# Expert weights of the first and the last pair handed over in smaller pieces

### Which function is being tuned?

```python
# for every expert e, over the tokens routed to it
h = silu(x @ w_exp_gate[e]) * (x @ w_exp_up[e])   # 2048 -> 256
y = h @ w_exp_down[e]                             # 256 -> 2048
```

### Which lines change?

For pair 1 the first half of gate and up weights is loaded as two quarters, the first of them once TensorE has done 4 of the 16 steps of pair 0; both report to `gu_landed0`, on which TensorE waits for the whole half. For the last pair the second half is issued as two quarters at the same instant, with a semaphore each, and TensorE waits for the last one only ahead of step 12. The last pair's down weights are issued as two halves of the columns, with a semaphore each, and TensorE waits for the second one only ahead of its third block of 512 columns. The counts of `gu_used` rise by one after the first quarter.

```diff
@@ -437,6 +437,11 @@
             gate, up = (a[f"w_exp_{x}"][0].rearrange("e (p k) n -> e p (k n)", p=P) for x in ("gate", "up"))
             down = a["w_exp_down"][0].rearrange("e (k p) n -> e p k n", p=P)
 
+            def load_quarter(i, h, w, q, sem):
+
+                part = slice(4 * CW * q, 4 * CW * (q + 1))
+                sp.dma_start(slot[:, 2 * h + w, part], (gate, up)[w][2 * i + h, :, part]).then_inc(S(sem), 16)
+
             def load_half(i, h, w, q):
 
                 part = slice(8 * CW * q, 8 * CW * (q + 1))
@@ -454,20 +459,36 @@
             load_dn(0, 0)
             sp.wait_ge(S("ssd_stored"), 16 * 4)
             load_dn(0, 1)
+            both = [(h, w) for h in range(2) for w in range(2)]
             for i in range(1, NPAIR):
                 for q in range(2):
-                    sp.wait_ge(S("gu_used"), 2 * i - 1 + q)
-                    for h in range(2):
-                        for w in range(2):
+                    if (i, q) == (1, 0):
+                        for quarter in range(2):
+                            sp.wait_ge(S("gu_used"), quarter + 1)
+                            for h, w in both:
+                                load_quarter(1, h, w, quarter, "gu_landed0")
+                    elif (i, q) == (NPAIR - 1, 1):
+                        sp.wait_ge(S("gu_used"), 2 * i + 1)
+                        for quarter, sem in ((2, "gu_landed1"), (3, "c_loaded")):
+                            for h, w in both:
+                                load_quarter(i, h, w, quarter, sem)
+                    else:
+                        sp.wait_ge(S("gu_used"), 2 * i + q)
+                        for h, w in both:
                             load_half(i, h, w, q)
                 sp.wait_ge(S("down_done"), 2 * i)
+                if i < NPAIR - 1:
+                    for h in range(2):
+                        load_dn(i, h)
+            for half, sem in ((0, "dn_landed"), (1, "par_loaded")):
+                cols = slice(1024 * half, 1024 * half + 1024)
                 for h in range(2):
-                    load_dn(i, h)
+                    sp.dma_start(dn[h][:, :, cols], down[2 * NPAIR - 2 + h, :, :, cols]).then_inc(S(sem), 16)
 
             gate, up = (a[f"w_exp_{x}"][0].rearrange("e (p k) n -> e p k n", p=P) for x in ("gate", "up"))
             sp.wait_ge(S("routed"), 6)
             with sp.If(sp.value_load(spill[0:1, :], min_val=0, max_val=2 * T) > 0):
-                sp.wait_ge(S("gu_used"), 2 * NPAIR)
+                sp.wait_ge(S("gu_used"), 2 * NPAIR + 1)
                 for j in range(3):
                     n = P if j < 2 else TS
                     sp.dma_start(h2_back[j][0:n, :], h2_dram[j * P:j * P + n]).then_inc(S("x_loaded"), 16)
@@ -929,7 +950,7 @@
             act.dma_start(h2_dram[TP:T], hn[0:TS, 2, :]).then_inc(S("h2_stored"), 16)
 
             for i in range(NPAIR):
-                act.wait_ge(S("gu_used"), 2 * i + 2)
+                act.wait_ge(S("gu_used"), 2 * i + 3)
                 if i:
                     act.wait_ge(S("act_ready"), i)
                 s.activation(sg, psum[:, 0, 0:CW], ACT.Silu).then_inc(S("gate_silu"), 1)
@@ -1456,13 +1477,17 @@
                 if i:
                     pe.wait_ge(S("act_ready"), i)
                 for k in range(KD):
-                    if k % 8 == 0:
-                        pe.wait_ge(S(f"gu_landed{k // 8}"), 64 * (i + 1))
+                    if k == 0:
+                        pe.wait_ge(S("gu_landed0"), 64 * (i + 1 + (i > 0)))
+                    if k == 8:
+                        pe.wait_ge(S("gu_landed1"), 64 * (i + 1))
+                    if k == 12 and i == NPAIR - 1:
+                        pe.wait_ge(S("c_loaded"), 32 + 64)
                     for h in range(2):
                         rows_ = slice(CAP * h, CAP * h + CAP)
                         last = mm(psum[rows_, 0, :].rearrange("p (w n) -> p w n", w=2), xe[i % 2][:, k, rows_],
                                   gate_up[h][:, :, k, :], start=(k == 0), stop=(k == KD - 1))
-                    if k % 8 == 7:
+                    if k % 8 == 7 or (i, k) == (0, 3):
                         last.then_inc(S("gu_used"), 1)
 
             def act_turn(i):
@@ -1479,6 +1504,8 @@
                 pe.wait_ge(S("dn_landed"), 32 * (i + 1))
                 pe.wait_ge(S("actT_ready"), i + 1)
                 for n in range(4):
+                    if n == 2 and i == NPAIR - 1:
+                        pe.wait_ge(S("par_loaded"), 16 * 17 + 32)
                     if i and n % 2 == 0:
                         pe.wait_ge(S("y_right" if n else "y_left"), i)
                     for f in range(2):
```

### What did one profiled run look like?

One profiled execution on the slowest core, in us unless ns is written; L12 is line 12 of the kernel. 1 busy time (PEld: TensorE's weight loads), 2 busy tenths in 40 slices (PEclk: granted clock), 3 DMA queues, 4 the chain that ended last, 5 costly groups with the idle time before them and its releaser, 6 DMA issues.

```text
span 1417.2 us, 14773 instructions
## 1 busy us (share of the span) xinstructions
PE 1186.0 (84%) x5922; PEld 641.6 (45%) x5922; DVE 517.5 (37%) x991; ACT 195.9 (14%) x319; POOL 260.9 (18%) x568
## 2 busy tenths in 40 slices
PE   4789999998998899989989868878878888877840
PEld 2345555654565565656657543323333333333310
DVE  2412476565454464435642362111112111111208
ACT  1302110100211311232210140000000000000003
POOL 4070188884000000011120000100000000010010
PEclk9899999999999899979999988998999999999975
DMA  9999477765766467432223446999999999999934
GB/s 338 374 351 366 144 272 261 273 228 195 236 232 227 142 234 262 154 95 89 90 75 119 152 160 235 418 421 420 412 416 397 405 402 411 402 410 400 420 155 133
DMA packets 140086, 387.02 MB, mean 273 GB/s; under 512 B 15211, under 2 KB 54501, under 8 KB 112558
## 3 DMA queue, kind: packets, MB, share of 16 engines
q1 hardware_dynamic: 132208, 361.91, 67.7%
q0 software_dynamic: 6528, 18.72, 3.8%
q10 hardware_dynamic: 1280, 5.42, 1.1%
HBM read 385.95 MB, written 23.13 MB: 289 GB/s over the span
## 4 chain that ended last, share of the span: by engine, by line
PE 47%; DMA 27%; DVE 9%; POOL 9%; SPq 3%; issue 3%; ACT 2%; POOLq 0%; DVEq 0%; ACTq 0%
DMA slot<-in_w_exp_up 22%; PE psum L1101 11%; PE psum L1463 11%; PE psum L1134 5%; PE psum L1388 5%; DMA slot<-in_w_ada 3%; PE psum L1000 3%; PE psum L1030 3%; POOL mem L558 1%; POOL sq L556 1%; POOL sq L559 1%; POOL mem L561 1%; POOL sq L560 1%; POOL sq L557 1%; SPq L443 1%
## 5 line engine op out<-in xcount | busy, mean ns | idle before, releaser
L1463 PE MATMUL psum<-slot,mem 128*64 128x512 f32 x1024 | 256.0, 659 | 66.8 <-DMA slot<-in_w_exp_up 65.9
L1101 PE MATMUL psum<-hT,slot 128*128 128x320 f32 (+1 forms) x1056 | 298.5, 442 | 0.0
L1101 PEld LDWEIGHTS psum<-hT,slot 128*128 128x128 f32 (+1 forms) x1056 | 199.0, 191 | 96.7 <-issue 21.5
L1463 PEld LDWEIGHTS psum<-slot,mem 128*64 128x64 f32 x1024 | 81.9, 151 | 232.0 <-issue 156.6
L2207 DVE TENSOR_TENSOR sq<-sq,psum 128x256 f32<-128x256 f32 x16 | 6.7, 422 | 328.1 <-ACT sq L935 328.1
L1487 PE MATMUL psum<-mem,sq 128*64 128x512 f32 x512 | 113.4, 595 | 8.3 <-issue 6.6
L1000 PE MATMUL psum<-slot,cT 128*8 128x512 f32 (+1 forms) x768 | 103.0, 647 | 20.7 <-DMA slot<-in_w_ada 20.7
L628 POOL DMA_INDIRECT moe_output<-mem,idx x16 | 16.2, 1010 | 481.8 <-ACT mem L939 481.8
L1134 PE MATMUL psum<-mem,slot 128*128 128x320 f32 x256 | 76.9, 458 | 0.0
L1388 PE MATMUL psum<-mem,slot 128*128 128x320 f32 x256 | 71.1, 441 | 5.4 <-DVE mem L2022 5.4
L1487 PEld LDWEIGHTS psum<-mem,sq 128*64 128x64 f32 x512 | 42.0, 137 | 69.5 <-issue 67.9
(11 more groups left out here) (448 smaller groups left out, 1259.7 us busy)
## 6 DMA issues: line engine op xcount, KB each, us to landing
slot<-in_w_ada SPq DMA_DIRECT2D x48, 2048.0 KB, 10.7
slot<-in_w_exp_gate SPq DMA_DIRECT2D x64, 1024.0 KB, 13.3
slot<-in_w_exp_up SPq DMA_DIRECT2D x64, 1024.0 KB, 16.4
mem<-in_w_exp_down SPq DMA_DIRECT2D x32, 2048.0 KB, 17.5
slot<-in_w_in SPq DMA_DIRECT2D x17, 2048.0 KB, 11.8
slot<-in_w_out SPq DMA_DIRECT2D x8, 2048.0 KB, 8.0
mem<-in_w_in SPq DMA_DIRECT2D x2, 2048.0 KB, 18.0
mem<-in_x_prompt ACTq DMA_DIRECT2D x1, 2048.0 KB, 12.1
```

The lines of the kernel that those rows point to most:

```text
L1101: last = mm(psum[0:wd, grp % 2, 0:T], w[:, k, q * P:q * P + wd], hT[:, k, :], start=(k == 0), stop=(k == KD - 1))
L1463: last = mm(psum[rows_, 0, :].rearrange("p (w n) -> p w n", w=2), xe[i % 2][:, k, rows_], gate_up[h][:, :, k, :], start=(k == 0), stop=(k ...
```

### How fast was the old version?

| what | before |
|---|---|
| median of the runs | 1426.47 us |
| the profiled execution's own time | 1419.03 us |
| its span | 1417.2 us |
| TensorE matmul busy | 1186.0 us (84%) |
| chain that ended last | PE 47%, DMA 27%, of it loads of up weights 22% |
| rate of all transfers, mean / in the expert stage | 273 / about 400 to 420 GB/s |
| first matmul of pair 0 | 859.17 us |
| first loads of pair 1: first half / second half issued | 866.29 / 873.16 us |
| down weights of pair 1 issued | 883.70 us |
| last half of gate and up weights issued | 1323.96 us |
| last down weights issued | 1334.46 us |
| last matmul of the experts ends | 1366.2 us |

### What happened to the run time?

About level: a run takes 0.3% less time than it did.

The changed kernel took 1421.51 us (median of 10 runs), the kernel before 1427.02 us in the runs beside it. The ratio is 0.997, with a 95% interval of 0.9957 to 0.9984: 4.3 us faster, 2.3 to 6.1 us by the interval. The two medians alone are 5.5 us apart.

The account below looks back on a forecast made before the run. The prediction took the expert stage to be bound by its loads. Start 2.5 us and end 4.6 us sum to about 7.1 us, less 0.6 us for shorter rows: 6.5 us, 1420.0 us, range 1416.0 to 1424.5.

Parts of the forecast that it names:

- The loads bound the expert stage: Expert stage from pair 2 on: the chain alternates loads and half a pair of matmuls; the DMA engines hardly pause.
- The start: Pair 1's first loads: 4 MB issued 3.5 us earlier, net gain about 2.5 us, kept because the stream stays saturated.
- The first gap that I expected: Behind the early 4 MB, from 874.2 to about 874.9 us: the stream pauses some 0.7 us before the next loads flow.
- another: Before the down weights: perhaps a second gap in the stream, as large as the first of some 0.7 us.
- The end: Last pair's second half in quarters: matmuls end near 1352.5 instead of 1357.15, 4.6 us; column halves keep down weights from holding.
- 0.6 us off for rows of half the length: Loads cut into shorter rows: may transfer a little slower, 0.6 us taken off the sum as an estimate.
- The other side: Last pair: clock at half for fourth quarter and down matmuls, 10.6 us longer, about 1430 us; chance of slower 0.03.

Follow-up runs that it names:

- the end alone: The whole change without the early quarters of pair 1, against the kernel before: ratio 0.9967, 4.7 us faster (2.7 to 6.7).
- the start alone: Only pair 1's first half in two early quarters, last pair's loads as before, against the kernel before: ratio 0.9978, 3.1 us faster.

### Why was the prediction right, and where one step was not?

The main cause of the measured 4.3 us is the end. With only the last pair's loads in pieces the kernel took 4.7 us less (2.7 to 6.7), as much as with the whole change; from the last pair's first gate and up matmul to the last down matmul it took 22.98 us, against 27.83 and 27.49 us in two records of the kernel before. The early start gains something by itself, but on top of the end the recorded stages leave it 0.6 us, less than the 2.1 us between those two records. The stage runs from the end of pair 0's gate and up matmuls to the end of the last down matmul, and instants in it are counted from its start.

- *The loads bound the expert stage, so a shift of their start is kept to the end.* Held for a delay. With pair 1's first half issued 6.9 us later the kernel took 7.8 us more, and the last gate and up weights landed 6.8 to 8.1 us later. It did not hold in general for a lead, as the next two points show.
- *The start: 3.5 us earlier, less a gap of 0.7 us, 2.5 us net, kept to the end.* This is the step that was mis-sized. The early quarters alone made the kernel 3.1 us faster (1.6 to 4.7), so the term exists by itself. But with the end in pieces as well it hardly shows: the whole change gained 4.3 us (2.3 to 6.1) and the end alone 4.7, where the two terms together would be 7.8. These intervals are wide, and by the medians it is 5.5 us for the whole against 2.7 and 4.2 for the parts, so the times alone do not prove it; the recorded stages, one execution each, point the same way: 489.83 us with both, 490.43 us with the end alone. In them TensorE reached the last pair 2.35 us sooner with both (465.10 us into the stage against 467.45) and then stood before the last weights: 0.58 us ahead of the fourth quarter and 0.72 us ahead of the second half of the down matmuls, where with the end alone there was no such wait. From the last pair's first matmul on it took 24.73 us instead of 22.98, so 1.75 of the 2.35 us went back. The reason is that the last bytes had not come sooner by as much. By the counts of their semaphores the fourth quarter landed 476.17 us into the stage with both and 476.50 with the end alone, the second half of the down weights at 486.14 and 486.46; in the two records of before the last gate and up weights landed at 475.19 and 476.54. So of the forecast 2.5 us at most 0.4 were left at the last gate and up weights in that execution.
- *Where the loads' lead went.* The first load left 3.4 us earlier. The first 10 us of the stream moved 3.58 MB instead of 4.08, which is 1.2 us at 424 GB/s. With every gate and up load from pair 1 on cut into two of 4 KB rows, but started at the old instant, they moved 3.68 MB, so the cut alone accounts for about 0.9 of the 1.2 us. The first gap that I expected, behind the first 4 MB, is hardly there (399 GB/s); but from 10 to 20 us into the stage, behind the issue of pair 1's down weights, where I had allowed for another, 379 GB/s flowed instead of 413, which is 0.8 us. After that the lead can be followed by the second half of each pair's gate and up matmuls, which waits for its load. At pair 2 it starts 49.5 to 50.0 us into the stage in the three records with the early start, against 51.5 to 51.8 in the three whose start is that of before (the kernel before twice, and the end alone): 1.5 to 2.3 us ahead. At pair 13 the latter have 409.91, 410.13 and 410.63; the whole change has 409.73, the start alone 409.43, and the whole change with the down weights loaded whole 407.74. So the lead was down to at most 1.2 us in two of the three records with the early start and kept in the third (2.2 to 2.9 us). What decides that stays open. The prediction took the stream to stay saturated, and that is not so all the way: in the kernel before, from 190 to 200 us into the stage, the DMA share was 0.95 and the rate 385 GB/s.
- *The end: 4.6 us from the quarters, with the down weights in halves of columns so that they do not hold it.* Held in mechanism and in size with the end alone: 4.5 to 4.9 us by the two records of before, 4.7 us in the timed runs. The halves of columns are not a safeguard but a part of the gain: with the down weights loaded whole the change gained only 2.0 us (-0.6 to 4.4), because the down matmuls waited 4.42 us for them.
- *0.6 us off for rows of half the length.* Too little for the first loads alone, which lost 0.9 us to them. In a full queue they are cheap: with all gate and up weights from pair 1 on in such rows, 126 MB, the kernel took 6.8 us more.
- *The other side: the new wait between quarters drops the clock.* It did not happen in the recorded execution; the waits were 0.58 and 0.72 us and the clock stayed at 1.00. The mechanism is real, though: with the down weights loaded whole, after the wait of 4.42 us, the down matmuls ran at first at a clock of 0.50, the lower of its two levels, and took 9.94 us instead of 7.09.

So it is in part luck that the forecast of 1420.0 us lay close to the measured 1421.5: of the two terms of its sum the end was sound, and the start could not simply be added to it.

The tail behind which the pieces let the work begin has a plain reading in the trace: the engines that share a load finish far apart. In the kernel before, the last four loads of gate and up weights were issued within 1.8 us, and the 64 counts of their semaphore came in over 19.4 us, where 4 MB take 10 us at 420 GB/s; in the changed kernel the DMA share falls from 0.91 over 0.42 to 0.10 within 14 us. The Trainium skill says in "DMA: Bandwidth & Descriptors", section "Why a DMA increments its semaphore by 16 and not by 1", that the engines of one DMA finish independently and that only the full count means that all data have landed; the trace agrees, with those counts and shares.

### What carries over to other kernels?

Two gains, one at the head of a stream of loads and one behind its last byte, are not to be added before asking what ends last once the second is in place: in the recorded execution the matmuls, reached sooner, waited for the last bytes. A lead at the head of a stream is to be followed to its last byte: in that execution one of 1.6 to 1.9 us at pair 2 was at most 0.4 us at the last gate and up weights. When the last load is cut so that work can follow it closely, the next load on the path has to be cut too, or the wait only moves there. And a stage that one record shows can be 2 us off the next record of the same kernel: below that, take a second record before explaining a difference.

### What did the hardware show that I had not expected?

Issuing loads became slow where they were cut into more and shorter rows. Timeline of SyncE in the changed kernel, the last pair's eight quarter loads and four loads of down weights (start, duration of the issue):

```profile
1335.24 0.33 SPq L443 DMA_DIRECT2D slot<-in_w_exp_gate  x1
...
1337.79 1.31 SPq L443 DMA_DIRECT2D slot<-in_w_exp_up  x1
1339.14 2.48 SPq L443 DMA_DIRECT2D slot<-in_w_exp_gate  x1
1341.66 2.15 SPq L443 DMA_DIRECT2D slot<-in_w_exp_up  x1
1345.74 9.85 SPq L486 DMA_DIRECT2D mem<-in_w_exp_down  x4
```

An issue of gate or up weights took at most 0.85 us in the expert stage before and up to 2.48 us here, and the four loads of down weights 9.85 us together, where the two whole ones took 0.89 us. With the end alone one such issue took 4.86 us. What in the queue makes the issue wait is not shown. The engines did not run dry meanwhile: from 1353 to 1357 us their share was still 1.03.

The Trainium skill's page "DMA: Bandwidth & Descriptors", section "Bandwidth", has the rule to batch DMAs to at least 1 MiB for at least 75% of peak, beside a table of loads issued from GpSimd. The loads here, issued by SyncE, were cut from 1 MiB to half of that; with all gate and up weights cut so, the stage took 500.64 us, against 493.05 and 495.17 us in two records of the kernel before, 1.1 to 1.5% more. With the loads one behind the other in a queue the loss was no larger than that; no run here shows such a load by itself.
